# First attention: the maxima's product over 128 rows, spread maxima, and sums inverted on partitions

## The diff under test

The fourth product of `scores` takes all 128 rows of `MINUS` and `SHIFT` instead of four; GpSimd clears both `SHIFT` tiles once, so the other rows are zero. The maxima's products and the maxima of the next half are placed one per step in steps 0 and 1 and two in step 2 instead of two in steps 0 and 1, and the transpose goes to step 3. In the first half, two sets of banks alternate. The denominator becomes four products with one column of ones, so that the sums of 128 queries lie on the partitions, in four columns; `inverse` inverts 128x4 and multiplies it into four identity matrices, in `ACCP`; `spread` is the former product with ones over that.

```diff
     def scores(i):
-        if i == 2:
+        if i == 3:
             p.wait_ge(pme, 4)
...
         if b == 0:
-            p.wait_ge(a_sh, g + 1)
-        nc.tensor.matmul(out_, MINUS[0:4, :], SHIFT[g % 2][0:4, :], start=False, stop=True).then_inc(a_s, 1)
+            p.wait_ge(a_sh, g + 3)
+        nc.tensor.matmul(out_, MINUS, SHIFT[g % 2], start=False, stop=True).then_inc(a_s, 1)
...
     def denominator(g):
         p.wait_ge(a_ad, KBL * (g + 1))
         p.wait_ge(a_top, 4 * min(g + 3, HALVES))
+        if g:
+            p.wait_ge(a_o, 2 * g)
+        for t in range(4):
+            mm = nc.tensor.matmul(PS[:, 4, t:t + 1], ACCP[g % 2][:, t * P:(t + 1) * P], ONES[:, 0:1],
+                                  start=True, stop=True)
+        mm.then_inc(a_dn, 1)
+
+    def spread(g):
+
+        p.wait_ge(a_rc, g + 1)
         nc.tensor.matmul(PS[:, 4, :], ONES[:, :], ACCP[g % 2], start=True, stop=True).then_inc(a_dn, 1)
...
             for n in range(BLOCKS // 2):                      # TensorE
                 g, s = divmod(n, KBL // 2)
                 ahead = g + 1 < HALVES
-                for i in (2 * n + 2, 2 * n + 3):
-                    if i < BLOCKS:
-                        scores(i)
-                if s < 2 and ahead:
-                    tops(g + 1, 2 * s)
                 if s == 2 and ahead:
+                    tops(g + 1, 2)
+                if 2 * n + 2 < BLOCKS:
+                    scores(2 * n + 2)
+                if s == 1 and ahead:
+                    tops(g + 1, 1)
+                if 2 * n + 3 < BLOCKS:
+                    scores(2 * n + 3)
+                if s == 0 and ahead:
+                    tops(g + 1, 0)
+                if s == 3 and ahead:
                     turned(g + 1)
                 if s == 3 and g:
                     denominator(g - 1)
                 values(2 * n)
                 values(2 * n + 1)
-                if s < 2 and ahead:
-                    tops(g + 1, 2 * s + 1)
+                if s == 4 and g:
+                    spread(g - 1)
+                if s == 2 and ahead:
+                    tops(g + 1, 3)
             denominator(HALVES - 1)
+            spread(HALVES - 1)
...
+            def inverse(g):                                   # VectorE
+
+                v.wait_ge(a_dn, 2 * g + 1)
+                link(nc.vector.reciprocal(PS[:, 4, 8:12], PS[:, 4, 0:4]))
+                nc.vector.tensor_tensor(ACCP[g % 2].rearrange("p (t n) -> p t n", t=4),
+                                        IDENT[:, :].unsqueeze(1).broadcast_to([P, 4, P]),
+                                        PS[:, 4, 8:12].unsqueeze(2).broadcast_to([P, 4, P]),
+                                        ALU.mult).then_inc(a_rc, 1)
+
             def divided(g):
-                v.wait_ge(a_dn, g + 1)
-                link(nc.vector.reciprocal(PS[:, 4, :], PS[:, 4, :]))
+                v.wait_ge(a_dn, 2 * g + 2)
                 v.wait_ge(a_o, 2 * g + 1)
                 nc.vector.tensor_tensor(mixed_part(g), PS[:, 4, :], mixed_part(g), ALU.mult).then_inc(a_o, 1)
...
                 summed(2 * n)
                 summed(2 * n + 1)
-                if s < 2 and ahead:
-                    top(g + 1, 2 * s)
-                    top(g + 1, 2 * s + 1)
+                if s < 3 and ahead:
+                    top(g + 1, s)
                 if s == 2 and ahead:
+                    top(g + 1, 3)
                     shift(g + 1)
                 if s == 3 and g:
+                    inverse(g - 1)
+                if s == 4 and g:
                     divided(g - 1)
+            inverse(HALVES - 1)
             gated(HALVES - 1)
             divided(HALVES - 1)
...
+            nc.gpsimd.memset(SHIFT[0].bitcast(F32), 0.0).then_inc(a_sh, 1)      # GpSimd
...
+            g_.wait_ge(pme, 4)
+            nc.gpsimd.memset(SHIFT[1].bitcast(F32), 0.0).then_inc(a_sh, 1)
```

More of the change, by code:

```diff
@@ L928, in _build @@
     QPARTS = [[s0_parts((2 * i + x) * H, H) for x in range(2)] for i in range(2)]
-    SHIFT = [PTB_[:, 8192 + 3584:8192 + 4096], s0_parts(7040, H)]
+    SHIFT = [s0_parts(7040, H), PTB_[:, 8192 + 3584:8192 + 4096]]
     PROB = [ar(A_S0 + 4 * H + i * H, H) for i in range(3)]
@@ L936, in _build @@
     TOP = [ar(A_S0 + 7552 + 4 * i, 4) for i in range(2)]
-    a_hi, a_lo, a_mx, a_top, a_tt, a_sh = (sem("a_" + x) for x in ("hi", "lo", "mx", "top", "tt", "sh"))
+    a_hi, a_lo, a_mx, a_top, a_rc, a_sh = (sem("a_" + x) for x in ("hi", "lo", "mx", "top", "rc", "sh"))
     a_s, a_p, a_ad, a_pv, a_dn, a_o = (sem("a_" + x) for x in ("s", "p", "ad", "pv", "dn", "o"))
@@ L950, in parts_made, with top_bank @@
         return (2, 4)[g] if g < 2 else g + 5
+    def top_bank(g, t):
+        return 0 if g == 0 and t % 2 else 4
     class Attention(Stage):
@@ L963, in pool_part @@
                     p.wait_ge(pme, h + 1)
-                nc.tensor.matmul(PS[:, 2 + h, :], POOLW_T[:, b, :], AV[:, b, 8 + h * H:8 + h * H + H],
+                nc.tensor.matmul(PS[:, 3 + 4 * h, :], POOLW_T[:, b, :], AV[:, b, 8 + h * H:8 + h * H + H],
                                  start=True, stop=True).then_inc(pm, 1)
@@ L969, in tops @@
                 p.wait_ge(a_hi, parts_made(g))
-                p.wait_ge(a_top, 4 * g + t)
+                if g or t > 1:
+                    p.wait_ge(a_top, 4 * g + t - (g == 0))
                 if t == 0 and g >= 3:
@@ L974, in tops @@
                     w = min(H, KEYS - c)
-                    mm = nc.tensor.matmul(PS[:, 4 + c // H, 0:w], QPARTS[g % 2][0][:, t * P:(t + 1) * P],
+                    mm = nc.tensor.matmul(PS[:, top_bank(g, t) + c // H, 0:w], QPARTS[g % 2][0][:, t * P:(t + 1) * P],
                                           KPARTS[0][kv_of(g)][:, c:c + w], start=True, stop=True)
@@ L981, in turned @@
                 if g:
-                    p.wait_ge(a_sh, g)
-                nc.tensor.transpose(PS[0:4, 6, 384:512], TOP[g % 2], IDENT[:, :]).then_inc(a_tt, 1)
+                    p.wait_ge(a_sh, g + 2)
+                nc.tensor.transpose(PS[0:4, 6, 384:512], TOP[g % 2], IDENT[:, :]).then_inc(a_mx, 1)
             def scores(i):
@@ L1020, in pe @@
             tops(0, 0)
+            tops(0, 1)
             pool_part(1, 0)
-            tops(0, 1)
+            tops(0, 2)
             pool_part(1, 1)
-            tops(0, 2)
             tops(0, 3)
@@ L1084, in pool_out @@
                 v.wait_ge(pm, n + 1)
-                nc.vector.scalar_tensor_tensor(MT[:, b, h * H:(h + 1) * H], PS[:, 2 + h, :],
+                nc.vector.scalar_tensor_tensor(MT[:, b, h * H:(h + 1) * H], PS[:, 3 + 4 * h, :],
                                                vec("pool_scale", b), AG[:, b, h * H:(h + 1) * H],
@@ L1089, in top @@
             def top(g, t):
-                v.wait_ge(a_mx, 4 * g + t + 1)
+                v.wait_ge(a_mx, 5 * g + t + 1)
                 nc.vector.reduce_max(TOP[g % 2][:, t:t + 1],
-                                     PS[:, 4:7, :].rearrange("p b t -> p (b t)")[:, 0:KEYS], AX_X).then_inc(a_top, 1)
+                                     PS[:, top_bank(g, t):top_bank(g, t) + 3, :].rearrange("p b t -> p (b t)")[:, 0:KEYS],
+                                     AX_X).then_inc(a_top, 1)
             def shift(g):
-                v.wait_ge(a_tt, g + 1)
+                v.wait_ge(a_mx, 5 * g + 5)
+                v.wait_ge(a_sh, g + 2 if g else 1)
                 nc.vector.tensor_tensor(SHIFT[g % 2][0:4, :].rearrange("q (t n) -> q t n", t=4),
@@ L1107, in summed @@
                     if g >= 2:
-                        v.wait_ge(a_dn, g - 1)
+                        v.wait_ge(a_dn, 2 * (g - 1))
                     nc.vector.tensor_tensor(acc, PROB[(i - 1) % 3], PROB[i % 3], ALU.add).then_inc(a_ad, 2)
@@ L1127, in dve @@
             pool_out(0)
+            top(0, 0)
+            top(0, 1)
             pool_out(1)
-            top(0, 0)
+            top(0, 2)
             pool_out(2)
-            top(0, 1)
+            top(0, 3)
             pool_out(3)
-            top(0, 2)
-            top(0, 3)
             shift(0)
```

## The computation

```python
def blocked_attention(q, k, v):          # 6 query heads, 2 key heads, 1024 queries, 1280 keys, width 128
    def one_block(qblk):
        s = jnp.einsum('bqhgd,bkhd->bhgqk', qblk, k, preferred_element_type=jnp.float32) * scale
        p = jax.nn.softmax(s, axis=-1).astype(v.dtype)
        return jnp.einsum('bhgqk,bkhd->bqhgd', p, v)
    ...

def even_mix(a_val, a_gate, q, b_gate, k_all, v_all, pool_w, pool_scale, w_out):
    ya = pool_mixer(a_val, pool_w, pool_scale)
    yb = blocked_attention(q, k_all, v_all)
    y = jnp.concatenate([ya * jax.nn.silu(a_gate), yb * jax.nn.silu(b_gate)], axis=-1)
    return y @ w_out
```

## Baseline

| what | us |
|---|---|
| median of three runs (lowest, highest) | 4319.9 (4314.85, 4324.03) |
| profiled execution: its time, its span | 4317.33, 4315.5 |
| TensorE busy in the whole program | 4092.1 |
| the stage, about | 365 to 678 of the span |
| busy from 450 to 475: TensorE, VectorE, ScalarE, GpSimd | 24.43, 20.33, 12.23, 16.40 |
| granted TensorE clock in 365 to 395, 395 to 425, from 425 on | 0.72, 0.89, 1.00 |
| from the reciprocal at 475.38 to the one at 524.15 in the chain of waits (two halves later) | 48.8 |

### One profiled run, no edit

How to read it: one execution, slowest core, us unless ns; L and a number is a source line. 1 busy time by engine, 2 the same in 40 slices (tenths; PEclk the granted TensorE clock), 3 DMA queues, 4 the chain that set the end, 5 groups by cost and what they waited for, 6 DMA issues and landing times.

```text
span 4315.5 us, 49651 instructions
## 1 busy us (share of the span) xinstructions
PE 4092.1 (95%) x19351; PEld 3081.5 (71%) x19351; DVE 2091.3 (48%) x2288; ACT 1323.8 (31%) x1996; POOL 1519.6 (35%) x880
## 2 busy tenths in 40 slices
PE   7999998889999998889999999999999899999998
PEld 5776554457777775578888888876667678888886
DVE  4264883775676776571443233324444654323322
ACT  3123441212222221231332232224554633223222
POOL 1534662011111111012344444434444544444443
PEclk8998999999999999999999999999999999999999
DMA  6110004431212115651233333321000033333333
GB/s 233 39 35 20 1 1 168 153 135 55 74 65 74 69 60 182 161 162 48 85 96 95 96 100 95 101 88 69 25 25 21 20 112 93 97 98 98 97 98 107
DMA packets 118853, 372.13 MB, mean 86 GB/s; under 512 B 18020, under 2 KB 33695, under 8 KB 114912
## 3 DMA queue, kind: packets, MB, share of 16 engines
q1 hardware_dynamic: 98960, 296.38, 21.9%
q0 software_dynamic: 12800, 59.50, 3.8%
q10 hardware_dynamic: 6928, 13.96, 0.9%
HBM read 329.37 MB, written 38.06 MB: 85 GB/s over the span
## 4 chain that ended last, share of the span: by engine, by line
PE 65%; issue 15%; DVE 9%; POOL 6%; DMA 2%; ACT 1%; SPq 1%; POOLq 0%; ACTq 0%; DVEq 0%
PE banks L276 22%; PE banks L3179 6%; POOL w_parts L261 6%; PE banks L1305 5%; PE banks L291 5%; PE banks L696 5%; PE banks L1680 4%; PE banks L996 2%; PE banks L3253 2%; PE banks L3282 2%; PE banks L3269 1%; PE banks L1661 1%; DMA w_ring<-in_weights 1%; PE banks L1711 1%; PE banks L999 1%
## 5 line engine op out<-in xcount | busy, mean ns | idle before, releaser
L261 POOL TENSOR_TENSOR w_parts<-w_ring,w_parts 128x1024 fp32r<-128x1024 f32 x344 | 842.7, 2451 | 1089.0 <-ACT w_parts L254 1087.4
L276 PE MATMUL banks<-x_high,w_parts 128*128 128x512 f32 x2944 | 912.0, 390 | 0.0
L254 ACT ACTIVATE w_parts<-w_ring 128x1024 fp32r<-128x1024 f32 x344 | 364.6, 1060 | 1281.5 <-PE banks L276 1273.6
L276 PEld LDWEIGHTS banks<-x_high,w_parts 128*128 128x128 f32 x2944 | 552.7, 188 | 116.8 <-issue 2.1
L276 PE MATMUL banks<-x_low,w_parts 128*128 128x512 f32 x1472 | 572.7, 389 | 0.0
L276 PE MATMUL banks<-hidden_high,w_parts 128*128 128x512 f32 x1600 | 482.0, 391 | 6.0 <-POOL w_parts L261 6.0
L3387 DVE TENSOR_TENSOR_SCAN arena<-arena,flags 128x128 f32<-128x128 f32 (+3 forms) x192 | 248.6, 1307 | 250.6 <-ACT arena L3328 248.6
L276 PEld LDWEIGHTS banks<-hidden_high,w_parts 128*128 128x128 f32 x1600 | 302.0, 189 | 70.7 <-POOL w_parts L261 6.8
L3068 DVE TENSOR_TENSOR hidden_high<-banks,gate_temps 128x512 f32 (+1 forms) x88 | 60.8, 691 | 571.9 <-PE banks L276 571.8
L276 PEld LDWEIGHTS banks<-x_low,w_parts 128*128 128x128 f32 x1472 | 276.4, 188 | 59.0 <-issue 1.9
L1305 PE MATMUL banks<-parts_b,w_ring_low 128*128 128x512 f32 x896 | 304.2, 406 | 15.0 <-DVE resid_low L394 10.0
(11 more groups left out here) (473 smaller groups left out, 6827.2 us busy)
## 6 DMA issues: line engine op xcount, KB each, us to landing
w_ring<-in_weights SPq DMA_DIRECT2D x488, 512.0 KB, 3.5
arena<-in_hy_dft SPq DMA_DIRECT2D x11, 1536.0 KB, 6.4
s_cl<-arena POOLq DMA_DIRECT2D x4, 1152.0 KB, 5.1
resid<-in_xT ACTq DMA_DIRECT2D x2, 2048.0 KB, 27.0
resid<-in_xT POOLq DMA_DIRECT2D x2, 2048.0 KB, 13.8
arena<-in_fn_seq POOLq DMA_DIRECT2D x1, 4096.0 KB, 24.6
resid_spill<-resid POOLq DMA_DIRECT2D x1, 4096.0 KB, 12.7
s_e<-arena POOLq DMA_DIRECT2D x4, 1024.0 KB, 5.2
```

What stands on the lines that cost most here:

```text
L254: nc.scalar.activation(WP[:, g % 2, 0, :], WR[:, (g % RING) * TILE:(g % RING + 1) * TILE], ACT.Identity).then_inc(w_hi, 1)
L261: nc.gpsimd.tensor_tensor(WP[:, g % 2, 1, :], WR[:, (g % RING) * TILE:(g % RING + 1) * TILE], WP[:, g % 2, 0, :].bitcast(F32), ALU.subtrac ...
L276: mm = nc.tensor.matmul(PS[:, bank + h // H, :], w[a][:, k % KB, :], srcs[b][:, k, at + h:at + h + H], start=(first and i + q == 0), stop= ...
```

## Expected

TensorE sets the pace, VectorE next. Per half 3.2 plus 1.0 less 1.8 less 0.5, about 2 us, times twelve about 24; start 3 more, end 1 worse: 26 us less, 4294 us (4279 to 4307).

## On the chip

Change in run time: -0.64%.

| | before | after |
|---|---|---|
| median of the runs side by side (lowest, highest), us | 4320.45 (4314.85, 4324.03), 4 runs | 4290.41 (4288.70, 4293.49), 4 runs |
| profiled execution: time, span, us | 4317.33, 4315.5 | 4291.51, 4289.7 |
| TensorE busy in the whole program, us | 4092.1 | 4061.0 |
| first product for the maxima to first output product, us | 359.90 to 677.94: 318.0 | 361.31 to 648.82: 287.5 |
| one half, from nine gatings in a row, us | (652.27 - 432.83) / 9 = 24.38 | (625.06 - 427.44) / 9 = 21.96 |

The ratio is 0.9936, with a 95% interval of 0.9923 to 0.9949: 30 us less. The stage alone got 30.5 us shorter; nine of its twelve halves account for 9 x 2.42 = 21.8 us of that. The two profiled executions lie only 25.8 us apart, as 4.7 us were lost outside the stage in them.

What follows compares the result with a forecast made beforehand.

Steps and rivals of the forecast that it cites:

- the one it put first: Product of four rows in each block of scores: over 128 rows it saves 3.0 to 3.4 us per half on TensorE.
- its maxima, not the reciprocal, sometimes hold TensorE up: VectorE's maxima, 1.49 us each, make TensorE wait about 1 us per half; the reciprocal does not.
- off the path except at the end: VectorE's reciprocal of 3.37 us made small: some 2.5 us per half freed, not on the path until the stage's end.
- TensorE's cost of the one-column products: Four added products per half, two passes each, with eight unhidden weight loads of about 0.2 us: 1.6 to 2 us.
- The maxima's waits: TensorE's waits for VectorE's maxima, about 1 us per half, should mostly go with the maxima spread over three steps.
- The sum per half: Gain in each query half of ten key blocks: 3.2 plus 1.0 less 1.8 less 0.5, about 2 us.
- VectorE's new waits: VectorE waits for later maxima's products, transposed maxima and spreading, holding back sums and exponentials: 0.3 to 0.8 us per half.
- The start: Slow-clocked start of the stage: some 3 us more gained beyond the twelve halves.
- The end: Chain from sums to first output product: loses the reciprocal, but modulation rows wait behind the spreading, 1 us worse.

## Review

### Why the prediction was right on the time, and where its reasons were off

The prediction said 4294 us (4279 to 4307) and faster; measured were 4290.41 us. The main cause is the one it put first, with a condition that it denied. A half, below, is one of the stage's twelve rounds: 512 queries of one head against ten blocks of keys.

**Main cause: TensorE no longer stumbles at the product that subtracts the maxima, and VectorE was made light enough to follow.** With that product put back to four rows and all else of the change kept, the kernel took 4317.48 us: 27 us of the 30 are gone. In the trace before, three products of a block take 0.80 us up to the four-row product and the next starts 0.43 us after it; over 128 rows these are 0.69 and 0.23 us. The weight loads show the same break: those of the four-row product and of the product behind it start only with these products (505.77 and 506.20 before), while over 128 rows the load at 506.56 runs 0.23 us ahead of its product at 506.79. Before, and after:

```profile
505.77 0.18 PEld L999 LDWEIGHTS banks<-parts_a 4*128 4x128 f32 x1 [0.37 <-issue]
...
506.20 0.53 PEld L996 LDWEIGHTS banks<-parts_a,resid_low 128*128 128x128 f32 x3 [0.25 <-issue]
```

```profile
506.56 0.19 PEld L1004 LDWEIGHTS banks<-parts_b,parts_a 128*128 128x128 f32 x1
```

One page bears on this: "TensorEngine Tiling (Array Packing)" of the Trainium skill, section Tiling Modes, states that changing the tiling mode, not just the tile, drains TensorE. If a product of four rows counts as another mode, the trace agrees as far as it goes: a gap on both sides of each such product (0.43 us instead of 0.23 behind it). That a drain is the cause no run here shows by itself.

**The failed step: "its maxima, not the reciprocal, sometimes hold TensorE up", and the 2.5 us freed on VectorE being "off the path except at the end".** That was read from the profile before, where it nearly held: TensorE was busy for 171.05 of 175 us and waited 4.0 us for maxima, though the chain of waits already ran over the reciprocal in every second half (7.7% of it). Once TensorE was faster it failed: with the product over 128 rows alone, the kernel took 4307.59 us and the half fell from 24.38 to 23.77 us instead of by 3; VectorE was busy for 156.91 of 175 us and the chain of waits ran along it. Shortening nothing but its reciprocal there, from 512 columns to 4 with the rest left uninverted, gave 4284.59 us and 22.00 us per half. With the change complete but for the new sums, and so with the full reciprocal, it was 4306.25 us instead of 4290.41. So the lighter reciprocal, its one-column products paid for, was worth 16 us as the last part added, and the sum of the prediction, which gave the 128 rows about 3.2 us per half whatever VectorE did, came out because both parts were there.

**TensorE's cost of the one-column products was mis-sized:** put at 1.6 to 2 us per half from eight weight loads of 0.2 us, measured 0.82 us from the first of the eight passes to the product behind them; they start about 0.1 us apart.

**The maxima's waits: the term was mis-sized and went another way.** The prediction took about 1 us of waits per half in the kernel before, and expected them to go, against 0.3 to 0.8 us of new ones. In the trace they were 4.0 us in 14 waits over 175 us (0.56 us per half of 24.38), and after the change they are 10.2 us in 8 (1.28 us per half of 21.96), all in front of the third tile's products. Spreading still helps in the faster stage: with the maxima in pairs again the half took 22.91 us instead of 21.96 and the kernel 4297.38 us.

**The sum per half** was forecast as 2.0 us and is 2.42 us. That it came so near is in part luck, since errors cancelled: the one-column products cost about 1 us less than was put, the waits for maxima grew by 0.7 us instead of falling by 1.0, and the freed time of VectorE, put at nothing, was worth 1.74 us net of those products as the last part added (23.70 us without both, 21.96 with them). The 128 rows, put at 3.2 us, were worth 2.97 us in that way (24.93 and 21.96 us). What VectorE's new waits cost, put at 0.5 us, was not measured. **The start** was given 3 us beyond that: from the first product for maxima to the second gating it is 72.93 us before and 66.13 us after, 6.8 us less, 2.0 us beyond two halves' worth; the granted clock from 365 to 385 was 0.57 before and 0.91 after. The same stretch took 67.10 us with the 128 rows alone, whose first half keeps its old order and banks, and 64.93 us with the four-row product put back, at clocks of 0.85 and 0.91: no single part of the change accounts for it. What the change does here and what differs from run to run was not separated. **The end** was put at 1 us worse; it is 0.7 us worse from the last value product on (8.29 against 7.58 us).

### What to carry to other kernels

An engine that nothing waits for is free only at the present pace: before a faster pacing engine is counted in full, lay the next engine's busy time per round beside the new round, with the waits that it cannot avoid, and shorten both. Here 20 us of VectorE stood against a new round of 21 us, which left no room for its waits for the maxima's products (14.0 of 175 us with the 128 rows alone, 1.9 us per half). A product with few rows in a stream of full ones is dear by what it does to its neighbours, which start-to-start times show and busy times hide; zero rows were the cheaper form here.

### What the runs showed of the hardware that was not expected

VectorE's sums of two tiles in SBUF, the on-chip memory, got slower with the change: from 425 to 600 they took 1.31 us each, and 0.98 us before. A faster stage alone does not explain it. With the four-row product put back the half took 24.93 us, and the sums 1.32 us:

```profile
L1137 DVE TENSOR_TENSOR arena<-arena 128x512 f32<-128x512 f32 x56 | 73.8, 1317 | 2.9
```

The timeline of GpSimd, VectorE and TensorE after:

```profile
497.78 1.74 POOL L1202 TENSOR_TENSOR parts_a<-arena,parts_a 128x512 fp32r<-128x512 f32 x1
498.48 1.60 DVE L1137 TENSOR_TENSOR arena<-arena 128x512 f32<-128x512 f32 x1
...
499.49 2.94 POOL L1214 TENSOR_TENSOR parts_a<-arena,parts_a 128x512 fp32r<-128x512 f32 x2
...
500.00 1.48 DVE L1114 TENSOR_REDUCE arena<-banks 128x1 f32<-128x1280 f32 x1
501.40 1.58 DVE L1137 TENSOR_TENSOR arena<-arena 128x512 f32<-128x512 f32 x1
501.59 0.53 PEld L980 LDWEIGHTS banks<-resid_low,parts_a 128*128 128x128 f32 x3 [1.69 <-issue]
501.62 0.82 PE L980 MATMUL banks<-resid_low,parts_a 128*128 128x512 f32 x3 [1.28 <-DVE arena L1114]
```

Each of the two sums ends 0.55 to 0.6 us after a GpSimd instruction does (at about 499.5 and 502.4), as if it had begun only then; the first sum of a half, for which GpSimd is idle at 493.94, takes 0.68 us. The same instruction took 1.72 us on average before; the one at 506.68 there began while GpSimd, busy from 506.55 on, was at work, and took 1.70 us. "SBUF — State Buffer" of the Trainium skill, section "SBUF: two separate sides", says that VectorE instructions with two SBUF inputs and GpSimd ones that read SBUF share a pair of ports under an exclusive lock, and the later one waits for the whole of the other; these rows agree. The maximum at 500.00 comes right behind the first of the two sums, and the one wait that TensorE has left in each half (1.28 us here) ends on that maximum. No run took GpSimd's part away, so what this costs the stage is not measured.
